# Group norm, bonus and gates of an RWKV-7 layer: made per four heads inside the recurrence instead of behind it

## The edit

Mean, variance, scale, bonus and shift of a quad become stages of the list, with names that begin with `g_`: the bonus and the transposed values one period after the quad's own, the norm two periods after it. The mean is one product with a block matrix (1/64 on its two diagonal blocks) in place of a sum by heads and a spread. The drain does the norm of the third quad, and what it can of the fourth's; the gates and the first unit rows of the output product are stages too, and `out` for tiles 0 to 5 no longer waits for tiles 6 and 7. Scale and gain are one VectorE operation, shift and bonus another. The products `rk` for the bonus move from GpSimd to VectorE, with four buffers in place of two. In the layer's first part, ScalarE's order of copies and factors is changed in three places. `state` and `mab` change places in memory.

```diff
+        state, e_mat = (core_buffer(n, [P, 2, 8, CH], "u_arr", 8192 + 4096 * j) for j, n in enumerate(("state", "e_mat")))
...
-                   [(n, k) for k in (0, 1) for n in FACTORS] + [("r", m) for m in range(4)] + [(n, k) for k in (2, 3) for n in FACTORS] +
+                   [(n, k) for k in range(3) for n in FACTORS] + [("r", m) for m in range(4)] + [(n, 3) for n in FACTORS] +
                    [("r", m) for m in range(4, KT)] + [(n, k) for k in (4, 5) for n in FACTORS] + [("v", 0, t) for t in range(TT)] +
-                   [(n, 6) for n in FACTORS] + [("v", 1, t) for t in range(TT)] + [(n, 7) for n in FACTORS])
+                   [(n, k) for k in (6, 7) for n in FACTORS] + [("v", 1, t) for t in range(TT)])
         PREP = "cum cm fl kk k2 b K B A0 A".split()
...
+                dve.memset(block[r, r], 1.0 / 64).then_inc(*rv.tell("block", 1 + j))
...
-        FILL = {(1, 0): ("gain", -1), (1, 1): ("gift", -1), (1, 2): ("query", -1), (1, 3): ("own", -1),
-                (2, 0): ("mak_mrk", 0, 0), (2, 1): ("link", -1, 1), (2, 2): ("mak_mrk", 0, 1), (2, 3): ("link", -1, 2),
-                (3, 0): ("mrb", 0), (3, 1): ("link", -1, 3), (3, 2): ("a_tok", 0), (3, 3): ("link", -1, 4),
-                (4, 0): ("b_tok", 0), (4, 1): ("link", -1, 5), (4, 2): ("k_tok", 0), (4, 3): ("link", -1, 6),
-                (5, 0): ("mak_v", 0, 0), (5, 1): ("mak_v", 0, 1), (5, 2): ("y", -1, 0), (5, 3): ("y", -1, 1)}
+        FILL = {(1, 0): [("gain", -1)], (1, 1): [("gift", -1)], (1, 2): [("query", -1)], (1, 3): [("own", -1)],
+                (2, 0): [("mak_mrk", 0, 0)], (2, 1): [("link", -1, 1), ("g_vt", -1)], (2, 2): [("g_mean", -2)], (2, 3): [("link", -1, 2), ("mak_mrk", 0, 1)],
+                (3, 0): [("mrb", 0)], (3, 1): [("link", -1, 3)], (3, 2): [("a_tok", 0), ("g_bonus", -1)], (3, 3): [("link", -1, 4)],
+                (4, 0): [("b_tok", 0), ("g_var", -2)], (4, 1): [("link", -1, 5)], (4, 2): [("k_tok", 0), ("g_rec", -2)], (4, 3): [("link", -1, 6), ("g_rstd", -2)],
+                (5, 0): [("mak_v", 0, 1)], (5, 1): [("mak_v", 0, 0)], (5, 2): [("y", -1, 0)], (5, 3): [("y", -1, 1)]}
 
         BONUS_AT = [(2, 1), (2, 3), (3, 1), (3, 3), (4, 1), (4, 3), (5, 2), (5, 3)]
 
@@ -994,15 +998,17 @@
                 exists = lambda back: 0 <= m + back < QUADS
 
                 def fill(l, n):
-                    name, back, *more = FILL[l, n]
-                    if m == 0 and (l, n) in BONUS_AT:
-                        return [("bonus", BONUS_AT.index((l, n)))]
-                    return [(name, m + back, *more)] * exists(back)
+                    bonus = [("bonus", k) for k, at in enumerate(BONUS_AT) if m == 0 and at == (l, n)]
+                    return bonus + [(name, m + back, *more) for name, back, *more in FILL[l, n] if exists(back)]
 
                 yield from [("first", m, p) for p in (1, 0)] * exists(0) + [("solve", m - 1)] * exists(-1)
                 if m == QUADS:
-                    yield from [("gain", m - 1), ("gift", m - 1), ("link", m - 1, 1), ("query", m - 1), ("link", m - 1, 2), ("own", m - 1)]
-                    yield from [("link", m - 1, c) for c in range(3, CHUNKS - 1)] + [("y", m - 1, u) for u in two]
+                    last, ahead = m - 1, m - 2
+                    yield from [("gain", last), ("gift", last), ("g_mean", ahead), ("link", last, 1), ("query", last), ("link", last, 2), ("own", last),
+                                ("link", last, 3), ("g_vt", last), ("link", last, 4), ("g_var", ahead), ("link", last, 5), ("gates", 0), ("link", last, 6),
+                                ("g_rec", ahead), ("gated", 0), ("y", last, 0), ("y", last, 1), ("low", 0), ("g_rstd", ahead), ("g_bonus", last),
+                                ("gates", 1), ("gated", 1), ("g_mean", last), ("low", 1), ("out", 0), ("out", 1), ("out", 2), ("g_var", last),
+                                ("g_rec", last), ("out", 3), ("out", 4), ("g_rstd", last), ("gated", 2), ("low", 2), ("out", 5), ("out", 6), ("out", 7)]
                     return
                 for l in LEVELS:
                     for u in two:
@@ -1011,14 +1017,22 @@
                         yield from [("x", m, l, u)] * exists(0) + fill(l, 2 + u)
 
         STAGES = list(stages())
-        ON_ACT = {"first": 2, "solve": 2, "x": 2, "gift": 3, "own": 2, "a_tok": 2, "b_tok": 2, "k_tok": 2, "link": 2}
-        ON_DVE = {"first": 2, "solve": 2, "z": 2, "gain": 2, "gift": 1, "query": 2, "mak_mrk": 2, "mrb": 2, "mak_v": 2, "link": 2, "y": 2}
-        cp = Steps("core_pe", STAGES)
+        ON_ACT = {"first": 2, "g_vt": 2, "g_mean": 2, "g_var": 1, "solve": 2, "x": 2, "gift": 3, "own": 2, "a_tok": 2, "b_tok": 2, "k_tok": 2, "link": 2}
+        ON_DVE = {"first": 2, "g_bonus": 2, "g_mean": 2, "g_rec": 1, "g_rstd": 4, "solve": 2, "z": 2, "gain": 2, "gift": 1, "query": 2, "mak_mrk": 2, "mrb": 2, "mak_v": 2, "link": 2, "y": 2}
+        GATED = (range(0, 4), range(4, 6), range(6, 8))
+        cp = Steps("core_pe", [s_ for s_ in STAGES if s_[0] not in ("g_rec", "gates", "gated", "low", "out")])
         ca = Steps("core_act", [s_ + (i,) for s_ in STAGES for i in range(1 if s_ == ("bonus", KT - 1) else ON_ACT.get(s_[0], 0))])
-        cv = Steps("core_dve", [s_ + (i,) for s_ in STAGES for i in ((1, 0) if s_[0] == "first" else range(ON_DVE.get(s_[0], 0)))])
+        RK_AT = (0, 1, 2, 3, 0, 1, 0, 1)
+        RK_AFTER = {("z", 0, l, 1): range(2 * l - 2, min(2 * l, KT)) for l in LEVELS}
+        cv = Steps("core_dve", [t_ for s_ in STAGES for t_ in [s_ + (i,) for i in ((1, 0) if s_[0] == "first" else range(len(GATED[s_[1]]) if s_[0] == "gated" else ON_DVE.get(s_[0], 0)))] + [("rk", k) for k in RK_AFTER.get(s_, ())]])
         cg = Steps("core_pool", [s_ for m in range(QUADS) for s_ in [("blank", m, u, p) for u in two for p in two] +
-                                            [t_ for l in LEVELS for t_ in ["zero"] * ((m, l) == (0, 3)) + [(n, m, l, u) for n in ("e", "fill") for u in two] +
-                                             [("rk", k) for k in (2 * l - 2, 2 * l - 1) if m == 0 and k < KT]]])
+                                            [t_ for l in LEVELS for t_ in ["zero"] * ((m, l) == (0, 3)) + [(n, m, l, u) for n in ("e", "fill") for u in two]]])
+
+        def group_banks(m, x_bank, one):
+            return x_bank if m == QUADS - 2 else one
+
+        def bonus_home(m, u):
+            return (rk[u][:], k_arr[:, u, :], k_arr[:, 2 + u, :], r_arr[:, u, :])[m]
...
                 elif name == "mrb":
-                    pe.wait_ge(*cv("mak_mrk", m, 0, 1))
+                    pe.wait_ge(*(cv("g_mean", m - 2, 1) if m >= 2 else cv("mak_mrk", m, 0, 1)))
                     gram(one, m, a_arr, r_arr, 0).then_inc(*cp.tell(*st))
                 elif name == "a_tok":
                     pe.wait_ge(*cv("mak_mrk", m, 1, 1))
@@ -1191,14 +1205,16 @@
                                 done = pe.matmul(other[u][half(1 - p), q * P:(q + 1) * P], s_arr[:, 2 * m + u, chunk(2 * q + p)], ident[:], start=True, stop=True)
                     done.then_inc(*cp.tell(*st))
                 elif name == "b_tok":
-                    pe.wait_ge(*cv("mrb", m, 1))
+                    pe.wait_ge(*(cv("g_bonus", m - 1, 1) if m else cv("mrb", m, 1)))
                     transposed(one, m, a_arr).then_inc(*cp.tell(*st))
                 elif name == "k_tok":
-                    pe.wait_ge(*ca("a_tok", m, 1))
+                    pe.wait_ge(*(ca("g_var", m - 2, 0) if m >= 2 else ca("a_tok", m, 1)))
                     transposed(other, m, k_arr).then_inc(*cp.tell(*st))
                 elif name == "mak_v":
                     u = st[2]
                     pe.wait_ge(*ca("k_tok" if u else "b_tok", m, 1))
+                    if u == 0 and m >= 2:
+                        pe.wait_ge(*cv("g_rstd", m - 2, 1))
...
+                elif name == "g_vt":
+                    banks = x_bank if m == QUADS - 1 else other
+                    pe.wait_ge(*(cv("g_mean", m - 1, 1) if m == QUADS - 1 else ca("own", m, 1)))
+                    for u in two:
+                        for t in range(TT):
+                            done = pe.transpose(banks[u][:, t * P:(t + 1) * P], v_arr[:, t, (2 * m + u) * P:(2 * m + u + 1) * P], ident[:])
+                    done.then_inc(*cp.tell(*st))
+                elif name == "g_bonus":
+                    banks = x_bank if m == QUADS - 1 else one
+                    pe.wait_ge(*(cv("g_rstd", m - 1, 1) if m == QUADS - 1 else cv("mrb", m + 1, 1)))
+                    for u in two:
+                        done = pe.matmul(banks[u][:], spread[0:HEADS, 2 * m + u, :], head_a[0:HEADS, :], start=True, stop=True)
+                    done.then_inc(*cp.tell(*st))
+                elif name == "g_mean":
+                    banks = group_banks(m, x_bank, one)
+                    pe.wait_ge(*cv("y", m, 1, 1))
+                    if m < QUADS - 2:
+                        pe.wait_ge(*cv("mak_mrk", m + 2, 0, 1))
+                    elif m == QUADS - 2:
```

(164 more changed lines are left out.)

46 lines of the change are left out of this document (9 added, 37 removed).

## The program it belongs to

```python
def rwkv7_time_mix(x, mu, w_rkv, w_o, ..., r_k, gn_g, gn_b):
    """RWKV-7 time mixing. x: (B, T, C) -> (B, T, C)."""
    ...
    def step(S, inp):
        r_t, w_t, k_t, v_t, kk_t, b_t = inp
        sa = jnp.einsum('bhij,bhj->bhi', S, -kk_t)
        S = (S * w_t[:, :, None, :] + sa[..., None] * b_t[:, :, None, :]
             + v_t[..., None] * k_t[:, :, None, :])
        y = jnp.einsum('bhij,bhj->bhi', S, r_t)
        return S, y
    ...
    _, y = lax.scan(step, S0, xs)
    y = jnp.moveaxis(y, 0, 1)

    mean = jnp.mean(y, axis=-1, keepdims=True)
    var = jnp.mean(jnp.square(y - mean), axis=-1, keepdims=True)
    y = ((y - mean) * lax.rsqrt(var + GN_EPS)).reshape(B, T, C)
    y = y * gn_g.astype(f32) + gn_b.astype(f32)
    bonus = jnp.sum(r_h * k_h * r_k.astype(f32), axis=-1, keepdims=True) * v_h
    y = (y + bonus.reshape(B, T, C)).astype(x.dtype)
    return (y * g) @ w_o
```

## Where the time went without the edit

| what | value |
|---|---|
| time before, median of 3 runs (lowest to highest) | 2950.77 us (2947.56 to 2952.32) |
| the profiled execution's own time | 2963.54 us |
| its span in the profile | 2961.7 us |
| mean granted TensorE clock | 0.944 |
| TensorE busy (share of the span) | 2751.0 us (93%) |
| VectorE busy | 1064.4 us (36%) |
| ScalarE busy | 610.4 us (21%) |
| GpSimd busy | 1774.1 us (60%) |
| share of TensorE in the chain that ended last | 85% |

### Profiler output for the unedited kernel

One profiled execution on the slowest core, in us unless ns is written; L12 is line 12 of the kernel. 1 busy time (PEld: TensorE's weight loads), 2 busy tenths in 40 slices (PEclk: granted clock), 3 DMA queues, 4 the chain that ended last, 5 costly groups with the idle time before them and its releaser, 6 DMA issues.

```text
span 2961.7 us, 49011 instructions
## 1 busy us (share of the span) xinstructions
PE 2751.0 (93%) x18522; PEld 2215.5 (75%) x18522; DVE 1064.4 (36%) x1616; ACT 610.4 (21%) x1157; POOL 1774.1 (60%) x1831
## 2 busy tenths in 40 slices
PE   8999978977787989999899999889999989999998
PEld 6888867666773678888788887668888878777677
DVE  2222053772443343330533311575333124022255
ACT  2111024422342121110211100252111001244121
POOL 5777667663330357776577776566677655645555
PEclk9999979988997789999899999899999998999899
DMA  4333312210000123333233333323333322322212
GB/s 129 94 93 96 93 39 86 75 51 3 4 4 1 47 68 96 96 96 96 65 93 96 96 96 89 107 86 111 89 96 96 96 82 72 91 61 67 80 36 82
DMA packets 116795, 226.00 MB, mean 76 GB/s; under 512 B 13088, under 2 KB 13856, under 8 KB 115616
## 3 DMA queue, kind: packets, MB, share of 16 engines
q1 hardware_dynamic: 114624, 209.46, 24.9%
q10 hardware_dynamic: 2016, 14.22, 1.3%
HBM read 221.53 MB, written 2.10 MB: 76 GB/s over the span
## 4 chain that ended last, share of the span: by engine, by line
PE 85%; DVE 6%; issue 3%; POOL 3%; ACT 3%; DMA 0%; DVEq 0%; SPq 0%; POOLq 0%; ACTq 0%
PE bank L221 22%; PE bank L223 22%; PE bank L222 22%; PE bank L299 2%; PE bank L1127 1%; POOL turn_a L1804 1%; PE bank L332 1%; DVE acc L295 1%; PE bank L1145 1%; PE bank L1081 1%; PE bank L1142 1%; PE bank L2228 1%; PE bank L2056 1%; POOL w_raw L1265 1%; PE bank L2047 1%
## 5 line engine op out<-in xcount | busy, mean ns | idle before, releaser
L207 POOL TENSOR_TENSOR w_lo<-w_raw,w_hi 128x512 fp32r<-128x512 f32 x778 | 1046.4, 1345 | 915.0 <-PE bank L223 843.1
L221 PE MATMUL bank<-x_hi,w_hi 128*128 128x512 f32 x2064 | 824.3, 399 | 28.9 <-POOL w_lo L207 13.0
L223 PE MATMUL bank<-x_hi,w_lo 128*128 128x512 f32 x2064 | 818.1, 396 | 0.0
L222 PE MATMUL bank<-x_lo,w_hi 128*128 128x512 f32 x2064 | 818.1, 396 | 0.0
L212 POOL TENSOR_SCALAR w_hi<-w_raw 128x512 fp32r<-128x512 f32 x778 | 555.1, 713 | 4.7 <-DMA w_raw<-weights 4.7
L221 PEld LDWEIGHTS bank<-x_hi,w_hi 128*128 128x128 f32 x2064 | 394.1, 191 | 120.5 <-issue 10.8
L223 PEld LDWEIGHTS bank<-x_hi,w_lo 128*128 128x128 f32 x2064 | 393.1, 190 | 88.7
L222 PEld LDWEIGHTS bank<-x_lo,w_hi 128*128 128x128 f32 x2064 | 393.7, 191 | 86.0
L520 DVE TENSOR_TENSOR f<-bank,rstd 128x512 f32<-128x512 f32 x88 | 56.7, 686 | 629.5 <-PE bank L223 622.8
L221 PE MATMUL bank<-mid_hi,w_hi 128*128 128x512 f32 x704 | 276.7, 393 | 0.7 <-POOL w_lo L207 0.7
L222 PE MATMUL bank<-mid_lo,w_hi 128*128 128x512 f32 x704 | 276.5, 393 | 0.0
(11 more groups left out here) (384 smaller groups left out, 3316.2 us busy)
## 6 DMA issues: line engine op xcount, KB each, us to landing
w_raw<-weights SPq DMA_DIRECT2D x778, 256.0 KB, 2.6
ada_w<-ada_in ACTq DMA_DIRECT2D x8, 1536.0 KB, 6.7
h<-xT SPq DMA_DIRECT2D x4, 512.0 KB, 7.1
out<-f SPq DMA_DIRECT2D x8, 256.0 KB, 2.2
mask_b<-mask_b_in ACTq DMA_DIRECT2D x1, 640.0 KB, 5.2
spread<-spread_in SPq DMA_DIRECT2D x1, 512.0 KB, 7.4
window<-window_in ACTq DMA_DIRECT2D x1, 512.0 KB, 4.0
masks<-masks_in SPq DMA_DIRECT2D x1, 320.0 KB, 7.3
```

Source lines behind the costliest of these rows:

```text
L207: pool.tensor_tensor(w_lo[:, (n - 1) % RW, :], w_raw[:, (n - 1) % RS, :], w_hi[:, (n - 1) % RW, :].bitcast(F32), ALU.subtract).then_inc(w_ ...
L221: pe.matmul(o, w_hi[:, s, c], hi, start=first, stop=False)
L222: pe.matmul(o, w_hi[:, s, c], lo, start=False, stop=False)
L223: done = pe.matmul(o, w_lo[:, s, c], hi, start=False, stop=last)
```

## Expected

TensorE was taken to bound the kernel (93% of the span). The terms -65 + 16 + 7 - 5 sum to -47 us, giving 2904 us, between 2882 and 2928 us.

## On the chip

Faster: a run takes 1.6% less time than it did.

| what | before | after |
|---|---|---|
| time, median of 4 runs (lowest to highest) | 2951.55 us (2947.56 to 2956.09) | 2904.59 us (2902.15 to 2910.35) |
| ratio after / before, 95% interval | | 0.9843 [0.9822, 0.9864] |
| span of the profiled execution | 2961.7 us | 2904.0 us |
| mean granted TensorE clock | 0.944 | 0.955 |

The kernel became 47 us faster; 2904 us were predicted. The profiled spans differ by 57.7 us, mostly because the profiled execution of before was 12 us above its median and that of after 1.6 us above its own: the first LoRA product of before starts at 426.0 us against 419.6 us after, ahead of all that the change touches. So stretches are compared from there on.

What follows compares the result with a forecast made beforehand.

Steps and rivals of the forecast that it cites:

- The stretch behind the recurrence: From the last head's output through the output product: most of the serial group work goes, 17 us instead of 82, minus 65 us.
- The recurrence: Inserted work is two thirds paid: plus 7 us in each of the last two periods, plus 2 us in the second.
- The drain: After the periods, the reciprocal and four gates stand ahead of the last outputs on VectorE: plus 7 us.
- The first period: It loses GpSimd's eight products of 1.26 us, some of them in the chain: minus 5 us.
- The rival: Two full periods pay every inserted operation whole, clock halves for one period: slower, about 2966 us; chance 0.02.

## Looking back

### Why the prediction was right in its time, and where its steps missed

The time came out at 2904.6 us for 2904 us forecast, but several terms of the sum were off: -14.0 us in the first period, -3.8 us in a stretch that the sum left out, +6.5 us in the recurrence, +4.0 us in the drain and +5.8 us behind it. That they cancelled to -1.5 us is luck.

**Main cause.** The 47 us come from two moves. Taking the eight `rk` products out of GpSimd's queue gave 16 to 20 us: alone on the kernel before, made on VectorE with four buffers in place of two, they gave 19.5 us (ratio 0.9934 [0.9906, 0.9963]), the first period falling from 77.1 to 57.0 us, and taking this back from the kernel after cost 15.6 us. How much of it is the engine and how much the two further buffers was not tried. The rest comes in the main from where the group work stands, 14 to 26 us of it by the measures below. Behind the recurrence nothing ran beside it, and TensorE's granted clock was 0.64 over the 82.2 us from the last `y` to the first output product; after the change that way is 16.1 us. The recurrence, the drain and the longer output product took back 22.5 + 11.0 + 6.9 us.

Two kernels with a part of the group work put back show which part pays. The norm of the first two groups, with the first four gates, pays little: put behind the recurrence again it made the stretch from the first write of `inv` to the next norm's sums 4 us longer (364.1 against 360.1 us), as the periods and the drain gave back nearly what the tail took. With bonus and transposed values of three groups behind the recurrence too, that stretch became 385.8 us. Against after the kernel was then 14 us slower by the ratios, 24 us by the medians and 26 us in the stretch, so the place is worth 14 to 26 us (the intervals of the two ratios overlap at their ends). The traced execution was the slowest of its four, and in it five pairs of products ran at half clock that took 7.2 us less in the other kernel. By the ratios some 13 us are left for the rest of the change (the new forms, ScalarE's order, the early output product); the traces show next to nothing for it, and this split stays open.

**The stretch behind the recurrence, forecast -65 us, measured -59.2 us.** That most of it would go was right, and so was the output product's becoming 7 us longer (forecast 1.9 + 1.9 us for the last variance and its spread and 3 us of waiting; measured 6.9 us, with 1.89 and 1.98 us of products and a wait of 2.11 us in the trace). The way from the last `y` to the first output product was forecast at 10 us and took 16.1 us. That term priced only VectorE's operations and one product at the full clock. The trace has the gate products of tiles four to seven (5 us) and the bonus spread of the last group (3.78 us, where two tiles take 1.9 us at the full clock) in the same chain, at a granted clock of 0.58. The early start of the output product is worth 6.0 us by the traces: with it undone, the way from the last `y` to the next norm took 79.5 us instead of 73.5 us. The kernels' times don't show it (ratio to before 0.9847 with it undone, 0.9843 after).

**The recurrence, forecast +16 us, measured +22.5 us.** The forecast put 9.6 us of products into a full period and let a third of them fall into TensorE's idle time (two thirds of 9.6 us are 6.4 us; the term was 7 us). That third is the step that failed. In the third period TensorE was idle 58.29 - 47.38 = 10.9 us before and 68.61 - 57.67 = 10.9 us after: every added microsecond of products was paid there. Over periods two to four TensorE's busy time rose by 26.3 us and its idle time fell by 3.8 us. A part is the clock of that execution: in the fourth period it was 0.92 after and 1.00 before, and two other kernels with the same program in these periods, at 0.95 and 0.97 there, took 17.9 and 19.9 us more than before. Why the idle moments take up so little is not shown; that they are waits of the recurrence's own chain, which inserted products shift and don't fill, would fit. VectorE's 8.8 us were not what was paid: with the reciprocals replaced by copies, periods three and four were only 0.6 us shorter each than in another kernel with the same program in them.

**The drain, forecast +7 us, measured +11.0 us.** The direction and the reason (the reciprocal and four gates ahead of the last outputs in VectorE's queue) were right as far as tested: without the reciprocal the drain was 31.6 us instead of 34.2 us. That is 2.6 us of the 11.0 us. What the term lacked is TensorE: its own busy time rose by 8.7 us there (13.2 to 21.9 us), and the forecast named only VectorE's queue.

**The first period, forecast -5 us, measured -19.0 us.** This is the largest miss. The forecast priced the products themselves, as it saw some of GpSimd's 1.26 us products in the chain, and neither the queue behind them nor the clock. Before, TensorE waited 17.0 us in this period for GpSimd's `e_mat`, which stood in GpSimd's queue behind `rk`, and `rk` waited 27.9 us for the bonus products that free its two buffers; the granted clock was 0.71. With `rk` alone moved it was 0.85: of the 20.1 us won, 11.4 us are shorter busy time of the same 1316 products, 8.7 us less idle time. In addition the first write of `inv` came 3.8 us nearer to the first LoRA product, which the sum left out. ScalarE's new order would do that, but it was not tried alone: the kernels that hold it, with other parts of the change, had 213 to 215 us there, the two without it 219 and 221 us.

**The rival** that the change would end slower, by operations paid at their whole length in the periods and a fallen clock, was near in its first half for TensorE (22.5 of 26.3 us were paid) and wrong in the rest: VectorE's operations were not paid on top, and the clock in periods two to four stayed at 0.92 to 1.00.

What stays open besides: without the reciprocals the kernel was 17 us faster than after by the ratios and 10.5 us by the medians, and only about 4 us of that are found in the stretches.

### What to carry to other kernels

Before work is moved into a loop, compare what it costs in both places by TensorE's granted clock and not only by its count: the same products cost twice as much in a stretch at half clock (two tiles' spread took 3.7 us there and 1.9 us at the full clock). A busy engine with short idle moments can still pay inserted work nearly in full, as TensorE did here with 22.5 of 26.3 us. A helper's product in another engine's in-order queue can hold the bottleneck engine far beyond its own length: eight products of 1.26 us on GpSimd, with two buffers, cost 16 to 20 us. And where single executions differ by several us, a stretch read from one trace needs the times of all executions beside it.

### What the runs showed of the hardware

TensorE can be busy without a gap and stay at half clock. In the kernel before, behind VectorE's reciprocal, in which TensorE stood still for 4.1 us, it was busy through 38 us of spread products and transposes, and the granted clock was 0.50 (1.2 GHz); it rose in the gate products. Busy time by stretch of the kernel before (stretch, its length, busy time and instructions of each engine, granted clock, DMA share, GB/s):

```profile
950.00:964.00 14.00, 14.00 (x17) 5.66 (x18) 8.65 (x15) 0.00 (x0) 0.00 (x0) 0.50 0.00 0
964.00:988.00 24.00, 24.00 (x49) 9.66 (x49) 10.86 (x16) 4.18 (x7) 0.00 (x0) 0.50 0.00 1
988.00:992.00 4.00, 4.00 (x11) 3.12 (x10) 1.38 (x2) 0.60 (x1) 0.00 (x0) 0.50 0.00 0
992.00:996.00 4.00, 3.79 (x15) 2.69 (x13) 2.66 (x5) 2.25 (x4) 1.92 (x3) 0.91 0.13 12
```

With the group work of three groups put behind the recurrence the same showed again: 18.40 of 18.42 us busy with mean, spread and variance products, at 0.50. Two tiles' spread takes 3.7 us there and 1.9 us in the periods. These products don't always stay at half clock: with the norm of only two groups behind the recurrence the same products in the same order ran at 1.00 for 7.6 us, after 3.6 us at 0.53. What decided between the two is not shown. The Trainium skill ("TensorE: Matmul & The Clock Gate", section "What's actually happening") says that the default state is throttled and that activity releases the throttle; the first line above, 14 us of spread products alone, busy throughout and at the lower level throughout, differs from that, and the measurement decides here.
